# A Griffin-style block on eight cores: norm statistics from the feature-major input, transposes by DMA two tiles earlier, and fewer cached weights

### What does this kernel compute?

```python
h = rms_norm(x, norm_g[l])
z = h @ w_in[l]                                  # (B,S,8192)
xa, ga, q, f_pre, i_in, gb, gm = jnp.split(z, SPLITS, axis=-1)
xa = causal_depthwise_conv(xa, conv_w[l], conv_b[l])
ya = rg_lru(xa, ...) * jax.nn.silu(ga)           # gated linear recurrence over time
out_a = ya @ proj_a[l]
f = lb + (1.0 - lb) * jax.nn.sigmoid(f_pre)
o = hgrn2_chunked(silu(q), 1.0 - f, i_in, log(f))  # 8 heads of 128, chunked linear attention
o = rms_norm(o, hg_norm_g[l])
out_b = (o * jax.nn.silu(gb)) @ proj_b[l]
g_a, g_b = jnp.split(jax.nn.sigmoid(gm + b_merge[l]), 2, axis=-1)
x = x + (g_a * out_a + g_b * out_b) @ w_out[l]
return rms_norm(x, final_norm_g)
```

### What does the change do?

- `ht_load` loads tile 1 and later in four fp32 parts on SyncE's queue into the ring `XR`; ScalarE writes each part to `HT` in bf16 and squares it in place, VectorE adds the squares up. `ht_make` sums over partitions with one fp32 product with a matrix of ones and takes the inverse root on ScalarE. The row loads, the diagonal matrices and their products are gone.
- Transposes go by DMA from tile 2 (`DT`, `DTK`) in place of tile 4.
- `PLAN`: 11 of 16 pieces are never stored and are loaded from fp32 in all tiles. Over 8 tiles that makes 500 software loads, 140 hardware loads and 25 stores.
- In tile 0, q and f of head 0 are also taken from the unnormalised tile and scaled afterwards, the first weight loads no longer wait for the first part of the input, and two of the four parts of that input go by GpSimd's queue in place of ScalarE's.
- Several constants of the scheduler, and two output groups of the last tile's stage moved earlier (`EARLY`).

```diff
@@ -21,15 +21,24 @@
 NSLOT = 14
 RESIDENT = 8
 XLAT = 8000.0
-DT = 4
+XLT = 6
+X2_AT = 3.2
+DT = 2
+DTK = 2
+CONST_AT = 0.17
+OLAT = 3000.0
+EARLY = 2
+HTL = 2.2
+HTM = 1.35
 GATES0 = (4, 4, 4, 4)
 I1_FIRST = 2
 LAST_X = [(NTILES - 1, 2), (NTILES - 1, 3)]
 RAWE = "dve"
 FNG_AT = 5.2
 LAST_PE = 4
-RAWQ = [(0, 4), (0, 6)]
-RAWF = [(0, m) for m in range(4, 8)]
+FIRST_RAW = [(0, 0)]
+RAWQ = FIRST_RAW + [(0, 4), (0, 6)]
+RAWF = FIRST_RAW + [(0, m) for m in range(4, 8)]
 FIRST_GATES = [("gma", 0, e) for e in range(8)] + [("gmb", 0, e) for e in range(8)]
 AB = 3000.0
 BD0 = 0.43
@@ -56,7 +65,8 @@
 PIDX = {ne: k for k, ne in enumerate(PIECES)}
 NP = len(PIECES)
 RESIDENT_PIECES = [PIDX["i", e] for e in range(4)] + [PIDX["wo", e] for e in range(RESIDENT - 4)]
-PLAN = (3, 3, 0, 4, 2, 4, 3, 1, 4, 2, 3, 4, 3, 4, 2, 3)
+NEVER = NTILES
+PLAN = (NEVER, NEVER, 0, NEVER, 2, NEVER, NEVER, 1, NEVER, 2, NEVER, NEVER, NEVER, NEVER, 2, NEVER)
 STORE = {k: PLAN[n % len(PLAN)] for n, k in enumerate(k for k in range(NP) if k not in RESIDENT_PIECES)}
 
 ENGINES = ("pe", "act", "dve", "pool", "sp")
...
@@ -235,7 +247,7 @@
         avail = {e: [] for e in ENGINES}
         free = {e: 0.0 for e in ENGINES}
         table = 0
-        dma_free = 0.0
+        dma_free = 4200.0
         q_free = {"sp": 0.0, "act": 0.0}
         for op in self.all:
             if op.npred == 0:
...
@@ -318,6 +330,8 @@
                     op.end = min(q_free[e], dma_free) + self.DMA_LAT + op.lat
                 else:
                     op.end = dma_free + self.DMA_LAT + op.lat
+                if op.fix:
+                    op.end = op.fix
             else:
                 op.end = start + op.cost
             done_t = max(done_t, op.end)
...
@@ -543,14 +554,8 @@
 
         def x_load(tile, j, after=()):
             T, b, i = r_XR.take()
-            P.emit("sp", lambda e: e.dma_start(out=T[:, :], in_=xv[tile, j]), writes=[b], dma_sem=s_xr[i], cost=450.0, nbytes=1 << 19, after=after, lat=XLAT if tile < 4 else 2000.0)
+            P.emit("sp", lambda e: e.dma_start(out=T[:, :], in_=xv[tile, j]), writes=[b], dma_sem=s_xr[i], cost=450.0, nbytes=1 << 19, after=after, lat=XLAT if tile < XLT else 2000.0)
             return T, b, i
-
-        def ht_load(tile):
-            p = tile % 2
-            after = [P.chains["dense"]] if "dense" in P.chains else ()
-            P.emit("pool", lambda e: e.dma_start(out=HT[p][:, :, :], in_=dram["xt"][tile]), writes=b_HT[p], dma_sem=s_ht[p],
-                   cost=560.0, nbytes=1 << 21, after=after)
 
         def ht_first():
             F = [GA[:, :, :].rearrange("p c t -> p (c t)").bitcast(F32), GB[:, :, :].rearrange("p c t -> p (c t)").bitcast(F32)]
@@ -558,8 +563,8 @@
             for g in range(4):
                 T, b = F[g // 2][:, (g % 2) * D:(g % 2 + 1) * D], (b_GA, b_GB)[g // 2][4 * (g % 2):4 * (g % 2) + 4]
                 T4.append((T, b))
-                XF.append(P.emit(("sp", "act")[g % 2], lambda e, g=g, T=T: e.dma_start(out=T.rearrange("p (c t) -> p c t", c=2), in_=dram["xt"][0, :, 2 * g:2 * g + 2, :]),
-                                 writes=b, dma_sem=s_xf[g], cost=450.0, nbytes=1 << 19, bias=FB))
+                XF.append(P.emit(("sp", "pool")[g % 2], lambda e, g=g, T=T: e.dma_start(out=T.rearrange("p (c t) -> p c t", c=2), in_=dram["xt"][0, :, 2 * g:2 * g + 2, :]),
+                                 writes=b, dma_sem=s_xf[g], cost=450.0, nbytes=1 << 19, bias=FB, fix=(7500.0, 10700.0, 10900.0, 13000.0)[g]))
             ps = Bank("b")
 
             def ones(S, bS, g):
@@ -586,26 +591,35 @@
                 dve(lambda e, c=c, T=T: e.scalar_tensor_tensor(HT[0][:, c, :], T[:, (c % 2) * TT:(c % 2 + 1) * TT], par(P_NG + c), RB[:, :], ALU.mult, ALU.mult),
                     b + [b_RB, b_PAR], [b_HT[0][c]], 670.0)
 
+        def ht_load(tile):
+            after = [P.chains["dense"]] if tile == 1 else live["hold2"] if tile == 2 else ()
+            p = tile % 2
+            last = None
+            for g in range(4):
+                T, b, i = r_XR.take()
+                P.emit("sp", lambda e, T=T, g=g: e.dma_start(out=T[:, :].rearrange("p (c t) -> p c t", c=2), in_=dram["xt"][tile, :, 2 * g:2 * g + 2, :]),
+                       writes=[b], dma_sem=s_xr[i], cost=450.0, nbytes=1 << 19, after=after, lat=XLAT if tile < XLT else 2000.0)
+                act(lambda e, T=T, g=g: e.activation(HT[p][:, 2 * g:2 * g + 2, :].rearrange("p c t -> p (c t)"), T[:, :], AF.Copy), [b], b_HT[p][2 * g:2 * g + 2], 1050.0)
+                act(lambda e, T=T: e.activation(T[:, :], T[:, :], AF.Square), [b], [b], 1050.0)
+                dve(lambda e, T=T: e.tensor_tensor(T[:, 0:TT], T[:, 0:TT], T[:, TT:D], ALU.add), [b], [b], 615.0)
+                if last is not None:
+                    U, bu = last
+                    dve(lambda e, T=T, U=U: e.tensor_tensor(T[:, 0:TT], T[:, 0:TT], U[:, 0:TT], ALU.add), [b, bu], [b], 615.0)
+                last = (T, b)
+            live["sum", tile] = last
+
         def ht_make(tile):
-            after = [P.chains["dense"]] if tile == 1 else ()
-            pt = Bank("b")
-            for j in range(4):
-                T, b, i = x_load(tile, j, after)
-                Q, bq, _ = r_JNK.take()
-                Q = Q[:, :].bitcast(BF16)
-                act(lambda e, T=T, Q=Q, j=j: e.activation(Q, T[:, :], AF.Square, accum_out=SMALL[:, j:j + 1]), [b], [bq, b_SMX], 1240.0)
-            rs = rsqrt_small(0, 4, D, b_SMX)
-            for j in range(4):
-                G, bg, _ = r_DG.take()
-                dve(lambda e, G=G, j=j: e.tensor_scalar(G[:, :], IDF[:, :], rs[:, j:j + 1], None, ALU.mult), [b_IDF, b_SMX], [bg], 210.0)
-                P.emit("pe", lambda e, G=G, j=j: e.matmul(pt.f32[:, j * 128:(j + 1) * 128], ONF[:, :], G[:, :], start=True, stop=True),
-                       [bg, b_ONF], [pt], cost=230.0, chain="rb")
-            act(lambda e: e.activation(RB[:, :], pt.f32, AF.Copy), [pt], [b_RB], 490.0)
+            T, b = live.pop(("sum", tile))
+            ps = Bank("b")
+            P.emit("pe", lambda e: e.matmul(ps.f32, ONF[:, :], T[:, 0:TT], start=True, stop=True), [b, b_ONF], [ps], cost=1100.0, chain="rb")
+            act(lambda e: e.activation(RB[:, :], ps.f32, AF.Ln, bias=EPSC[:, 0:1], scale=1.0 / D), [ps, b_EPSC], [b_RB], 590.0, T_LE)
+            act(lambda e: e.activation(RB[:, :], RB[:, :], AF.Exp, scale=-0.5), [b_RB], [b_RB], 530.0, T_LE)
             H, bH = HT[tile % 2], b_HT[tile % 2]
             for c in range(NCH):
                 dve(lambda e, c=c: e.scalar_tensor_tensor(H[:, c, :], H[:, c, :], par(P_NG + c), RB[:, :], ALU.mult, ALU.mult),
                     [bH[c], b_RB, b_PAR], [bH[c]], 670.0)
 
+        live = {}
         b_WBF = bl("WBF", NP)
         nload = {}
         groups = []
@@ -616,7 +630,7 @@
             k = PIDX[(name, e_)]
             if k in kept:
                 return kept[k]
-            hold = () if tile else XF[0:1] if not nload else groups[-LOOK:][:1] if len(groups) >= LOOK else ()
+            hold = () if tile else groups[-LOOK:][:1] if len(groups) >= LOOK else ()
             nload[k] = 1
             if k in RESIDENT_PIECES:
                 i = len(kept)
@@ -656,8 +670,6 @@
         def hsrc(tile):
             p = tile % 2
             return (lambda k: HT[p][:, k, :]), (lambda k: [b_HT[p][k]])
-
-        live = {}
 
         def xa_group(tile, m):
             it = tile % NT
@@ -718,28 +730,30 @@
             M, bM = live.pop(("mm", tile, m))
             dve(lambda e: e.tensor_tensor(SG[:, m, :], M[:, :], SG[:, m, :], ALU.mult), [bM, b_SG[m]], [b_SG[m]], 615.0)
 
-        def raw_copy(T, ps, b):
-            if RAWE == "dve":
+        def raw_copy(T, ps, b, scaled):
+            if scaled:
+                dve(lambda e: e.tensor_tensor(T[:, :], ps.f32, RB[:, :], ALU.mult), [ps, b_RB], [b], 615.0)
+            elif RAWE == "dve":
                 dve(lambda e: e.tensor_copy(T[:, :], ps.f32), [ps], [b], 615.0)
             else:
                 act(lambda e: e.activation(T[:, :], ps.f32, AF.Copy), [ps], [b], 490.0)
 
         def q_group(tile, m):
-            ps = group_fm("q", m, tile, *hsrc(tile))
+            ps = group_fm("q", m, tile, *hsrc(1 if (tile, m) in FIRST_RAW else tile))
             Q, bQ, _ = r_QT.take()
             if (tile, m) in RAWQ:
                 B, bB, _ = live["bb", tile, m] = r_BB.take()
-                raw_copy(B, ps, bB)
+                raw_copy(B, ps, bB, (tile, m) in FIRST_RAW)
                 act(lambda e: e.activation(Q[:, :], B[:, :], AF.Silu), [bB], [bQ], 490.0, T_SILU)
             else:
                 act(lambda e: e.activation(Q[:, :], ps.f32, AF.Silu), [ps], [bQ], 490.0, T_SILU)
             live["q", tile, m] = (Q, bQ)
 
         def f_group(tile, m):
-            ps = group_fm("f", m, tile, *hsrc(tile))
+            ps = group_fm("f", m, tile, *hsrc(1 if (tile, m) in FIRST_RAW else tile))
             S, bS, _ = r_SS.take()
             if (tile, m) in RAWF:
```

(33 more changed lines are left out.)

### What did one profiled run look like?

One profiled execution on the slowest core, in us unless ns is written; L12 is line 12 of the kernel. 1 busy time (PEld: TensorE's weight loads), 2 busy tenths in 40 slices (PEclk: granted clock), 3 DMA queues, 4 the chain that ended last, 5 costly groups with the idle time before them and its releaser, 6 DMA issues.

```text
span 1381.5 us, 25650 instructions; the slowest of 8 cores (1373.2 to 1381.5 us)
## 1 busy us (share of the span) xinstructions
PE 1340.6 (97%) x7106; PEld 643.5 (47%) x7106; DVE 1059.3 (77%) x1934; ACT 923.5 (67%) x1651; POOL 438.3 (32%) x757
## 2 busy tenths in 40 slices
PE   5988999999999999999999999999999999999998
PEld 2443444544444444444444444444444544444443
DVE  5676898787877877797767985778887787787565
ACT  4776878766677666777656675666767666667652
POOL 4333555444544433332222331223311213111110
PEclk9999999999999999999999999999999999999999
DMA  9999889999999999998999979796577766665371
GB/s 163 175 199 188 129 143 192 173 210 177 183 208 177 220 183 205 212 215 208 231 218 237 241 173 217 179 257 173 158 204 177 205 182 193 168 189 131 109 227 62
DMA packets 151274, 258.78 MB, mean 187 GB/s; under 512 B 44000, under 2 KB 44128, under 8 KB 150240
## 3 DMA queue, kind: packets, MB, share of 16 engines
q0 software_dynamic: 46368, 89.94, 43.7%
q1 hardware_dynamic: 74016, 158.81, 38.5%
q10 hardware_dynamic: 30752, 8.40, 3.7%
HBM read 301.91 MB, written 37.75 MB: 246 GB/s over the span
## 4 chain that ended last, share of the span: by engine, by line
PE 89%; DMA 5%; ACT 2%; issue 2%; DVE 1%; POOL 1%; ACTq 0%; DVEq 0%; SPq 0%; POOLq 0%
PE PS L643 67%; PE PS L651 14%; DMA WS<-wpk 2%; DMA WR<-wpk 2%; PE PS L857 1%; PE PS L855 1%; PE PS L691 1%; PE PS L694 1%; PE PS L822 1%; PE PS L840 1%; DMA ONT<-ONB 1%; DMA GA<-xt 1%; PE PS L815 0%; PE PS L875 0%; POOL WS L633 0%
## 5 line engine op out<-in xcount | busy, mean ns | idle before, releaser
L643 PE MATMUL PS<-HT,WS 128*128 128x512 bf16 x3584 | 833.9, 381 | 13.2 <-ACT QT L735 3.5
L643 PEld LDWEIGHTS PS<-HT,WS 128*128 128x128 bf16 x3584 | 347.0, 98 | 404.2 <-issue 26.7
L633 POOL DMA_DIRECT2D WS<-wpk x305 | 167.6, 553 | 370.2 <-PE PS L643 233.0
L680 DVE SCALAR_TENSOR_TENSOR XC<-XA,PAR,XC 128x512 f32<-128x512 f32 x192 | 142.6, 745 | 1.6
L540 POOL TENSOR_SCALAR SMALL<-SMALL 128x4 f32<-128x4 f32 (+1 forms) x101 | 33.4, 331 | 313.8 <-DVE SMALL L862 225.9
L643 PE MATMUL PS<-SGB,WS 128*128 128x512 bf16 x512 | 117.2, 379 | 0.0
L541 POOL TENSOR_TENSOR SMALL<-SMALL,NHALF 128x4 f32<-128x4 f32 (+1 forms) x101 | 111.5, 1104 | 13.1 <-POOL SMALL L540 0.9
L643 PE MATMUL PS<-SG,WS 128*128 128x512 bf16 x512 | 113.9, 379 | 0.0
L845 ACT ACTIVATE SBF<-ST,G 128x128 bf16<-128x128 f32 x192 | 76.1, 396 | 24.4 <-DVE ST L849 20.3
L823 DVE TENSOR_TENSOR ATT<-PS,MSK 128x512 bf16<-128x512 f32 x64 | 43.2, 688 | 64.1 <-PE PS L822 59.1
L752 DVE TENSOR_TENSOR_SCAN BB<-KEEP,BB 128x512 f32<-128x512 bf16 x64 | 76.8, 1215 | 2.8 <-ACT BB L751 2.7
(11 more groups left out here) (143 smaller groups left out, 2279.2 us busy)
## 6 DMA issues: line engine op xcount, KB each, us to landing
WS<-wbf SPq DMA_DIRECT2D x335, 256.0 KB, 4.5
WS<-wpk POOLq DMA_DIRECT2D x305, 256.0 KB, 10.5
XR<-x SPq DMA_DIRECT2D x58, 512.0 KB, 9.7
wbf<-WS SPq DMA_DIRECT2D x80, 256.0 KB, 7.6
y<-XR SPq DMA_DIRECT2D x30, 512.0 KB, 5.5
HT<-xt POOLq DMA_DIRECT2D x7, 1024.0 KB, 13.0
WR<-wpk POOLq DMA_DIRECT2D x8, 256.0 KB, 20.7
HT<-x SPq DMA_DIRECT2D x2, 512.0 KB, 4.7
```

The source lines that it names most:

```text
L633: P.emit("pool", lambda e: e.dma_start(out=W.phys[:, :], in_=dram["wpk"][k]), [], [W], dma_sem=s_ws[1], cost=560.0, nbytes=1 << 19, after= ...
L643: P.emit("pe", lambda e, k=k: e.matmul(ps.f32, W.phys[:, k * 128:(k + 1) * 128], src(k), start=(k == 0), stop=(k == 7)), [W] + src_bufs(k) ...
L680: dve(lambda e, k=k: e.scalar_tensor_tensor(C[:, :], X[:, k:k + TT], par(P_CW + 8 * k + m), C[:, :], ALU.mult, ALU.add), [bX, bC, b_PAR], ...
```

### What were the times without the change?

| | before |
|---|---|
| median of 2 runs | 1382.93 us (1380.43 to 1385.43) |
| profiled execution, its own time | 1383.09 us |
| its span on the slowest core | 1381.5 us |
| TensorE busy | 1340.6 us (97%) |
| VectorE, ScalarE, GpSimd busy | 1059.3, 923.5, 438.3 us |
| TensorE idle in the first 30 us | 14.8 us, first matmul at 13.38 us |
| software queue q0, hardware queues q1 and q10 | 43.7%, 38.5%, 3.7% of 16 engines' span |
| HBM | 301.91 MB read, 37.75 MB written |
| issues: weight pieces by software, by hardware, stores of them | 305, 335, 80 |

### What was predicted before the run?

TensorE, busy 97% of the span, was taken to set the end: 1383 - 8 (transposes) - 3 (statistics) - 3 (start) + 2 (waits in tile 2) = 1371 us, 8 in 10 between 1357 and 1388.

### Faster or slower?

The edit cost 4.4% of the run time.

The changed kernel is slower: ratio 1.0437 to the kernel before, 95% interval 1.041 to 1.0465. Its undisturbed runs take 1435.95 to 1447.97 us; the kernel before takes 1380.43 to 1385.43 us. (In other executions of both kernels the cores of one die ran at a lower clock, up to 1619.32 us for the changed one; the comparison leaves them out.) The profiled execution took 1447.56 us.

The account below looks back on a forecast made before the run.

Parts of the forecast that it names:

- tile 2 stays full, with transposes now among its loads: Tile 2, DMA engines: they stay full while transposes join the loads, for which 2 us of waits were added.
- the DMA share is 1.00 and TensorE waits for nothing: Between 400 and 500 us of the kernel before: DMA share 1.00, no TensorE waits; later the share falls to 0.65.
- The surplus falls in the late tiles, where there is room.: DMA engines: about 100 us more work, 86 to 94% of the span, would fall in late tiles, which have room.
- The other side: Tile 2 to the end: nearly full DMA delays weights and transposed blocks, clock drops: 1400 us; slower by over 2%, chance 0.07.
- Transposes off TensorE: Tiles 2 and 3: 128 of 288 transposes leave TensorE, at most 15 us, counted as 8 us saved.
- Statistics: TensorE: 56 diagonal products, 10.6 us, give way to seven fp32 products of 512 columns, saving 3 us.
- Start: First 30 us: two more groups on the raw tile and sooner weight loads may fill 3 us of TensorE's idle.

### Why was the prediction wrong?

**The main cause.** The changed kernel is slower because transposes issued to the DMA engines two tiles earlier, in groups, meet engines that are full of weight loads, and under the new plan stay full to the end. They land late (median 8.8 us for keys and 8.5 us for outputs in place of 5.4 and 5.0, at worst 27.0 us on the slowest core), ScalarE is held at their issue and VectorE in front of what they bring, and TensorE stops: 102.8 us idle in place of 40.9. With every transpose taken off the DMA queues, and all else of the change kept, the kernel took 1378.87 us against the changed kernel's 1435.95 to 1447.97. Which of the two holds costs more, ScalarE's or VectorE's, is not shown.

**Which half of the change does it.** With transposes from tile 4 and the new plan: 1400.97 to 1411.70 us. With transposes from tile 2 and the old plan: 1432.55 and 1442.95 us, but 1422 to 1426 us on the cores that kept their clock (the others show a granted clock of about 0.81 for 150 to 160 us, which gaps in their work do not explain). With both put back: 1384.00 to 1388.16 us. So the earlier transposes cost some 40 us under either plan, and the new plan adds some 20 us with either tile. Without any transpose by DMA the new plan takes 1378.87 us, no more than the kernel before; the old plan was not run that way.

**The step that failed: the charge of 2 us for "tile 2 stays full, with transposes now among its loads".** In the profiled executions TensorE's idle time from 345 to 1370 us went from 8 us to 74 us (64 us on cores 1 and 2, where no matmul's record is missing); 34.5 of the 74 us lie between 345 and 690 us, in the stages of tiles 2 and 3, where it had been 0.1 us. I had read "the DMA share is 1.00 and TensorE waits for nothing" as proof that full engines are harmless. It was proof for weight loads, which are issued many pieces ahead into 14 slots. It said nothing about a transfer whose result the next instruction of an engine needs.

**"The surplus falls in the late tiles, where there is room."** The surplus was sized well: the queues' shares sum to 95.8%, forecast 94%, and a software MB cost 6.9 us of the engines where 6.7 was taken. But the room in the late tiles was what let their transposes land in a median of 3.9 to 5.1 us; in the changed kernel the late stages have 7.0 to 11.5 us. The forecast counted the surplus as capacity and not as latency of another queue. On the transposes' own queue the packets took 136 us of the engines against 51 before (9.4% and 3.7% of the spans), where I had added 30 (the 51 include 1 MB of input).

**The other side, "nearly full DMA engines make weights and transposed blocks late, with a clock that drops after each gap: 1400 us".** This was the mechanism, with its chance put too low and its price at less than a third: 17 us over the kernel before, measured 1.0437 times it, some 60 us. TensorE waited for no weight piece. The clock did drop: in the two stretches with 12 and 15 us of idle, 400 to 500 and 1100 to 1200 us, the mean granted clock was 0.93, that is 2.4 GHz for part of the stretch and 1.2 GHz for the rest, with gaps in TensorE's work before the fall. The mean over the span, 0.973 in place of 0.995, makes some 78 us at 1.2 GHz in place of some 14. TensorE's busy time rose by 2.6 us (9.8 us on core 1, with all records) although about 10 us of work had been taken from it.

**The terms that held.** Transposes off TensorE: 8 us forecast for 128. The variant with all 512 on TensorE has 224 more than the kernel before, and 9.0 us more busy time (1349.6 against 1340.6) after 3.4 us less for statistics, so (9.0 + 3.4) / 224 = 55 ns each, 7 us for 128, as an estimate. Statistics: 3 us forecast, 3.4 measured (10.6 to 7.2). Start: 3 us forecast, idle of the first 30 us down by 4.7. These 15 us were real, and the stalls were four times as large: 66 us more idle between 345 and 1370 us.

**What the Trainium skill has on it.** The Trainium skill's page "DMA: Bandwidth & Descriptors" (Queues, rings and completion order) says that each DMA engine serves its queues in turn, a packet at a time. The trace fits that, if the profile's packets are the page's: a transpose has 47872 / 88 = 544 packets, or 34 per engine, and a software packet took 0.644 x 1446 x 16 / 73728 = 0.20 us of its engine. If each packet of a group of four waits for one software packet, that makes 4 x 34 x 0.20 = 27 us, an estimate; the worst landing in the changed kernel was 22.9 to 30.3 us by core. But three groups of four landed within 13.5 us among software loads, and no run here separates this from other reasons for which a group lands late.

### What carries over to other kernels?

Full DMA engines were harmless here only to transfers that are issued far ahead. Before work goes from a compute engine to a DMA that the same engine's next instruction needs, look at the DMA share of those stages, and at how many such transfers are issued close together: the price is their landing time in company, not alone (2.4 us against 26). Here 128 transposes on TensorE cost 7 us and the same work on DMA some 40 us; the Trainium skill's page "VectorE: DVE Perf Modes" (Rules for kernel authors) says to use TensorE for a 128x128 transpose if PSUM will do as its destination, and the variant with all transposes on TensorE, at 1378.87 us, agrees: no kernel here with transposes by DMA took less in the median.

### What did the runs show of the hardware?

- Issuing a transpose took 1.2 us of ScalarE's queue as a rule, but 10.0 to 13.1 us for the last of four issued within 8 us while the engines were full (399, 533 and 588 us in the changed kernel). ScalarE stood idle for 12.6, 8.9 and 11.5 us of that.
- Groups of four transposes with a landing of over 20 us are seen, on the slowest cores, only where software loads run. In the kernel before, groups as large in stages with a DMA share of 0.49 to 0.74 landed in a median of 4 to 5 us, and the slowest transpose of that kernel took 15.7 to 19.0 us by core.
- DMA shares of 0.82 to 0.96 from 345 to 1200 us, about three quarters of it software loads, cost TensorE 0.0 us of idle as long as no transposes were on the engines with them.
